# Two more expert units fetched before the output projection, the first expert product placed before half of the shared down product, and mixer waits and row spreads rearranged

### Which function is being tuned?

```python
h = layer_norm(x, ln_in_g, ln_in_b)
proj = h @ w_in[l] + b_in[l]
(conv_in, r_q, r_f, r_i, r_g, a_q, a_c, i_q, i_k, i_w, gate_in) = jnp.split(proj, split_points, axis=-1)
y_conv = conformer_conv(conv_in, ...)      # depthwise conv, LayerNorm over 512 channels, silu, projection
y_rnn = hgrn2(r_q, r_f, r_i, r_g, ...)     # gated recurrence, rms_norm per head, gate, projection
y_att = dsa_attention(a_q, a_c, i_q, i_k, i_w, ...)   # top-64 latent attention, 8 heads, projection
merged = g[:, :, 0] * y_conv + g[:, :, 1] * y_rnn + g[:, :, 2] * y_att
h = layer_norm(DEEPNORM_ALPHA * h + merged @ w_out[l], ...)
# channel mixer: 32 experts, top 4 of each token, and one shared expert
a, u = jnp.split(jnp.einsum('td,edf->tef', xb, w_gu), 2, axis=-1)
hh = jax.nn.silu(a) * u * gates[..., None]
routed = jnp.einsum('tef,efd->td', hh, w_dn)
a_s, u_s = jnp.split(xb @ ws_gu, 2, axis=-1)
y_ffn = routed + (jax.nn.silu(a_s) * u_s) @ ws_dn
h = layer_norm(DEEPNORM_ALPHA * h + y_ffn, ...)
```

### Which lines change?

Units 2 to 5 are all fetched once s_ot is up, ahead of the first half of w_out; before, units 2 and 3 were. Units 2 and 3 go to a new place, the second half of the token list xT, which is now stored slot by slot instead of channel block by channel block. The units behind them move up by two places, so that unit 16 is now the one in the place of the shared down weights. The copies into xT write with a stride of 8 elements, and GpSimd's copies out of it read with that stride. On TensorE, add_residual(1) stands before the second gather, shared_down(0) after it, and shared_down(1) after up(0). In the mixer several waits stand later or are gone, and the two reciprocal roots are spread over rows by transposes of a broadcast column instead of a product of ones with a diagonal that VectorE built.

```diff
-        xT = area(XT, KD, SLOTS_ALL)
+        xT = area(XT, SLOTS_ALL, KD)
+        early = pool[:, XT + 2 * UNIT:XT + 4 * UNIT]
...
+        def unit_place(p, j):
+            u = 6 * p + j
+            if u in (2, 3):
+                return NUNIT + u - 2, 0
+            n = u if u < 2 else u - 2
+            return n % NUNIT, n // NUNIT
...
             k, g = 4 * (n % 2) + 2 * half, n // 2
-            return xT[:, k:k + 2, g * SEQ:(g + 1) * SEQ]
+            return xT[:, g * SEQ:(g + 1) * SEQ, k:k + 2].rearrange("p s k -> p k s")
...
                     sp.wait_ge(s_ot, 1)
                     load_unit(0, 2)
                     load_unit(0, 3)
+                    load_unit(0, 4)
+                    load_unit(0, 5)
...
-            for u in (*range(4, 12), 15, 12, 13, 14, *range(16, 6 * NPAIR)):
+            for u in (*range(6, 14), 17, 14, 15, 16, *range(18, 6 * NPAIR)):
                 p, j = divmod(u, 6)
-                if u < NUNIT:
-                    if u == 15:
+                if u < NUNIT + 2:
+                    if u == 17:
                         sp.wait_ge(s_turn, free_at[15])
-                    elif u == 14:
+                    elif u == 16:
                         sp.wait_ge(s_sdn, 1)
                     elif u % 2 == 0:
-                        sp.wait_ge(s_turn, free_at[16 + (u - 4) // 2])
+                        sp.wait_ge(s_turn, free_at[16 + (u - 6) // 2])
                 else:
-                    p_out, j_out = divmod(u - NUNIT, 6)
+                    p_out, j_out = divmod(u - NUNIT - 2 * (u < NUNIT + 4), 6)
...
-            sp.wait_ge(s_gh, 2 * (NPAIR - 2))
+            sp.wait_ge(s_dn, 2 * (NPAIR - 2))
...
                     pool_e.tensor_copy(xw[p % 2][:, :, e * CAP:(e + 1) * CAP],
-                                       xT[:, :, bass.ds(first_places[2 * p + e], CAP)]).then_inc(s_xw, 1)
+                                       xT[:, bass.ds(first_places[2 * p + e], CAP), :].rearrange("p s k -> p k s")).then_inc(s_xw, 1)
...
-                    rsqrt(crs, banks(7)[:, SEQ:SEQ + TB])
-                    diagonals(cvs[:, 0:SEQ], crs, TB).then_inc(s_cdg, 1)
+                    ask_rsqrt(crs, banks(7)[:, SEQ:SEQ + TB])
...
-                    rsqrt(rrs, banks(2)[:, 0:8])
-                    diagonals(ls, rrs, 8).then_inc(s_rdg, 1)
+                    ask_rsqrt(rrs, banks(2)[:, 0:8])
...
                 pe.wait_ge(s_pT, 1 if b == 0 else 3)
-                if b == 1:
-                    pe.wait_ge(s_oT, 1)
                 for half in range(2):
                     for s_ in range(b + 1):
-                        ins = T.matmul(banks(4 + half), c_tok_major[:, s_, :],
+                        ins = T.matmul(banks(4 + 2 * b + half), c_tok_major[:, s_, :],
...
+                if m == 0:
+                    pe.wait_ge(*src_ready)
                 feat(banks(t % 2)[:, SEQ:2 * SEQ], slot(item, 4, D), m * P, src=src, nk=4).then_inc(s_turn, 1)
-            pe.wait_ge(s_aT, 1)
-            pe.wait_ge(s_oT, 2)
             level(0)
...
-                    pe.wait_ge(s_cdg, 1)
-                    T.matmul(banks(7)[:, SEQ:2 * SEQ], ones, cvs[:, 0:SEQ], start=True, stop=True).then_inc(s_csp, 1)
-            pe.wait_ge(s_cT2, 1)
+                    pe.wait_ge(s_pout, POW_CONV)
+                    for b in range(TB):
+                        ins = T.transpose(banks(7)[:, SEQ + b * P:SEQ + (b + 1) * P], crs[:, b:b + 1].to_broadcast((P, P)), ident)
+                    ins.then_inc(s_csp, 1)
...
-                    pe.wait_ge(s_rdg, 1)
-                    for z in range(2):
-                        ins = T.matmul(banks(4 + z), ones, ls[:, 512 * z:512 * z + 512], start=True, stop=True)
+                    pe.wait_ge(s_pout, POW_RNN)
+                    for n in range(8):
+                        ins = T.transpose(banks(4, 2)[:, n * P:(n + 1) * P], rrs[:, n:n + 1].to_broadcast((P, P)), ident)
                     ins.then_inc(s_rsp, 1)
-            pe.wait_ge(s_ot, 1)
...
             gather(0)
             pe.wait_ge(s_sh, 1)
-            arrived(pe, I_SDN)
-            w_sdn = slot(I_SDN, 2, D)
-            shared_down(0)
+            add_residual(1)
             pe.wait_ge(s_xa, 1)
             pe.wait_ge(s_xv, 1)
             gather(1)
             find_slot_info(0)
-            add_residual(1)
-            shared_down(1).then_inc(s_sdn, 1)
+            arrived(pe, I_SDN)
+            w_sdn = slot(I_SDN, 2, D)
+            shared_down(0)
             for p in range(NPAIR):
                 up(p)
+                if p == 0:
+                    shared_down(1).then_inc(s_sdn, 1)
```

More of the change, by code:

```diff
@@ L161, in build @@
         v_tok = part(1024).rearrange("p (b n) -> p b n", b=TB)
-        gate_tmp = part(512).rearrange("p (a t) -> p a t", a=2)
         ri_bias = part(512)
@@ L167, in build @@
         dw = part(4 * TAPS).rearrange("p (c k) -> p c k", c=4)
+        part(120)
+        gate_tmp = part(512).rearrange("p (a t) -> p a t", a=2)
         def hd(t, i):
@@ L215, in build @@
         XT = EXTRA + 2 * SLOT
-        xT = area(XT, KD, SLOTS_ALL)
+        xT = area(XT, SLOTS_ALL, KD)
+        early = pool[:, XT + 2 * UNIT:XT + 4 * UNIT]
         at = XT + KD * SLOTS_ALL
-        rw = area(at, KD, NE)
-        hid = area(at, F_E)
-        silu_e = area(at + F_E, F_E)
+        token_of = [exact_area("token_of0", at, SEQ),
+                    exact("token_of1", [P, SEQ], consts_at + 4 * P)]
+        silu_e = area(at + SEQ, F_E)
         logit_parts = silu_e
-        token_of = [exact_area("token_of0", at + 2 * F_E, SEQ),
-                    exact("token_of1", [P, SEQ], consts_at + 4 * P)]
-        assert at + 2 * F_E + SEQ <= POOL_F
+        rw = area(at + SEQ + F_E, KD, NE)
+        hid = area(at + SEQ + F_E, F_E)
+        assert at + SEQ + 2 * F_E <= POOL_F
         ffn_gain, ffn_bias = extra[:, SLOT:SLOT + D], extra[:, SLOT + D:SLOT + 2 * D]
@@ L240, in build @@
         s_con = sem("consts_loaded"); s_lm = sem("level_masks_loaded")
-        s_w = [sem(f"weights_in_slot{i}") for i in range(WSLOTS)]; s_un = [sem(f"expert_weights_in_units{2 * i}and{2 * i + 1}") for i in range(NUNIT // 2)]
+        s_w = [sem(f"weights_in_slot{i}") for i in range(WSLOTS)]; s_un = [sem(f"expert_weights_in_units{2 * i}and{2 * i + 1}") for i in range(NUNIT // 2 + 1)]
         s_h0 = sem("h_block0_ready"); s_h = sem("h_block1_ready"); s_hTp = sem("hT_in_psum"); s_hT = [sem("hT_block0_ready"), sem("hT_block1_ready")]
@@ L253, in build @@
         s_conv = sem("conv_ready"); s_mean = sem("conv_mean_ready"); s_sqr = sem("conv_squares_ready")
-        s_cdg = sem("conv_rstd_diagonal"); s_csp = sem("conv_rstd_spread")
+        s_csp = sem("conv_rstd_spread")
         s_cen = sem("conv_centred"); s_var = sem("conv_var_ready"); s_cn = sem("conv_normed")
@@ L266, in build @@
         s_on = sem("rnn_o_in_psum"); s_osq = sem("rnn_o_squares_ready"); s_ms = sem("rnn_ms_ready")
-        s_rdg = sem("rnn_rstd_diagonal"); s_rsp = sem("rnn_rstd_spread")
+        s_rsp = sem("rnn_rstd_spread")
         s_ot = sem("rnn_oT_ready")
@@ L332, in build @@
                  + [ring[:, UNIT * i:UNIT * (i + 1)] for i in (8, 9, 10, 11, 0, 1, 2, 3, 4, 5, 6, 7)])
+        def unit_place(p, j):
[4 more added lines that the diff above has]
+            return n % NUNIT, n // NUNIT
         def unit(p, j):
-            return UNITS[(6 * p + j) % NUNIT]
+            at_u, _ = unit_place(p, j)
+            return UNITS[at_u] if at_u < NUNIT else early[:, (at_u - NUNIT) * UNIT:(at_u - NUNIT + 1) * UNIT]
         def units_arrived(eng, p, j):
-            u = 6 * p + j
-            eng.wait_ge(s_un[u % NUNIT // 2], 32 * (u // NUNIT + 1))
+            at_u, n = unit_place(p, j)
+            eng.wait_ge(s_un[at_u // 2], 32 * (n + 1))
         gu_d = w_expert_gu[0].rearrange("e (k p) n -> e p k n", p=P)
@@ L368, in build @@
         minus_half = small[:, 56:57]
+        POW_CONV, POW_RNN = 4, 5
         ssq, crs = small[:, 12:14], small[:, 14:16]
@@ L407, in load_unit @@
             def load_unit(p, j):
-                dst, sem_in = unit(p, j), s_un[(6 * p + j) % NUNIT // 2]
+                dst, sem_in = unit(p, j), s_un[unit_place(p, j)[0] // 2]
                 if j < 4:
@@ L671, in _ @@
                     ins = nc.scalar.copy(oT_att[:, 4 * half:4 * half + 4, b * P:(b + 1) * P],
-                                         banks(4 + half).rearrange("p (h t) -> p h t", h=4))
+                                         banks(4 + 2 * b + half).rearrange("p (h t) -> p h t", h=4))
                 ins.then_inc(s_oT, 1)
@@ L1035, in merge @@
                     V.tensor_tensor(merged[:, m, :], merged[:, m, :], gate_tmp[:, n % 2, :], ALU.add).then_inc(s_mg, 1)
-            def diagonals(dst, cols, n):
-                return V.tensor_tensor(dst.rearrange("p (n t) -> p n t", n=n), consts[:, 0:1, :].to_broadcast((P, n, P)),
-                                       cols.rearrange("p (n o) -> p n o", o=1).to_broadcast((P, n, P)), ALU.mult)
```

(26 more changed lines are left out.)

### What did one profiled run look like?

How to read it: one execution, slowest core, us unless ns; L and a number is a source line. 1 busy time by engine, 2 the same in 40 slices (tenths; PEclk the granted TensorE clock), 3 DMA queues, 4 the chain that set the end, 5 groups by cost and what they waited for, 6 DMA issues and landing times.

```text
span 605.9 us, 7588 instructions
## 1 busy us (share of the span) xinstructions
PE 586.0 (97%) x3074; PEld 386.4 (64%) x3074; DVE 269.3 (44%) x589; ACT 116.5 (19%) x223; POOL 41.3 (7%) x70
## 2 busy tenths in 40 slices
PE   8999999998999999999999999999999999999983
PEld 6888888846788898888854874544443333334331
DVE  3327999869777831311123563333322222222116
ACT  4221111661411330000001210111111111111110
POOL 4111000000000001000001101101010000011000
PEclk9999999999999999999999999999999999999997
DMA  8996844234300049279065645999999999999991
GB/s 285 390 382 227 282 160 175 80 138 138 140 1 2 1 143 361 80 242 363 2 248 196 251 140 215 376 393 393 393 392 394 394 394 395 394 394 394 394 371 73
DMA packets 66055, 154.27 MB, mean 255 GB/s; under 512 B 2430, under 2 KB 3716, under 8 KB 66020
## 3 DMA queue, kind: packets, MB, share of 16 engines
q1 hardware_dynamic: 63956, 147.91, 66.0%
q0 software_dynamic: 1488, 4.62, 2.4%
q10 hardware_dynamic: 576, 1.25, 0.6%
HBM read 152.70 MB, written 1.06 MB: 254 GB/s over the span
## 4 chain that ended last, share of the span: by engine, by line
PE 84%; DVE 6%; ACT 3%; DMA 2%; SPq 2%; POOLq 1%; issue 1%; POOL 0%; DVEq 0%; ACTq 0%
PE ps L1295 36%; PE ps L1618 17%; PE ps L1634 8%; PE ps L1303 5%; PE ps L1605 5%; DMA ring<-in_w_expert_gu 2%; PE ps L1586 2%; PE ps L1533 2%; PE ps L1308 1%; SPq L410 1%; PE ps L1446 1%; POOLq L533 1%; PE ps L1417 1%; ACT pool L643 1%; PE ps L1594 1%
## 5 line engine op out<-in xcount | busy, mean ns | idle before, releaser
L1295 PE MATMUL ps<-hT,ring 128*128 128x256 f32 x864 | 192.6, 380 | 0.3 <-DVEq L978 0.3
L1295 PEld LDWEIGHTS ps<-hT,ring 128*128 128x128 f32 x864 | 163.0, 190 | 24.1 <-issue 2.2
L1618 PE MATMUL ps<-ring,hT 128*64 128x512 f32 x384 | 85.3, 593 | 2.8 <-DMA ring<-in_w_expert_gu 2.8
L1618 PEld LDWEIGHTS ps<-ring,hT 128*64 128x64 f32 x384 | 28.0, 137 | 57.8 <-issue 53.8
L1220 DVE SCALAR_TENSOR_TENSOR pool<-pool,ps 128x256 f32<-128x256 f32 x16 | 7.7, 481 | 101.1 <-ACT pool L744 101.1
L1233 DVE TENSOR_TENSOR y_low<-ps,y_high 128x512 fp32r<-128x512 f32 x32 | 22.1, 691 | 60.6 <-ACT y_high L751 60.6
L925 DVE SCALAR_TENSOR_TENSOR pool<-pool 128x256 f32<-128x256 f32 x120 | 47.8, 481 | 0.3
L1295 PE MATMUL ps<-pool,ring 128*128 128x256 f32 x192 | 45.3, 379 | 0.0
L1634 PE MATMUL ps<-ring,consts 128*64 128x512 f32 x192 | 43.8, 598 | 0.4 <-ACT consts L748 0.4
L1295 PEld LDWEIGHTS ps<-pool,ring 128*128 128x128 f32 x192 | 36.5, 190 | 5.0
L1033 DVE SCALAR_TENSOR_TENSOR pool<-pool,ps 128x256 f32<-128x256 f32 x16 | 6.7, 421 | 67.9 <-ACT pool L697 67.9
(11 more groups left out here) (285 smaller groups left out, 606.7 us busy)
## 6 DMA issues: line engine op xcount, KB each, us to landing
ring<-in_w_expert_gu SPq DMA_DIRECT2D x48, 1024.0 KB, 14.4
ring<-in_w_in SPq DMA_DIRECT2D x14, 2048.0 KB, 15.0
ring<-in_w_expert_dn SPq DMA_DIRECT2D x24, 1024.0 KB, 13.8
pool<-in_w_expert_gu SPq DMA_DIRECT2D x16, 1024.0 KB, 11.7
pool<-in_w_expert_dn SPq DMA_DIRECT2D x8, 1024.0 KB, 13.8
ring<-in_w_out SPq DMA_DIRECT2D x2, 2048.0 KB, 14.7
ring<-in_w_att_proj SPq DMA_DIRECT2D x1, 2048.0 KB, 7.6
ring<-in_w_conv_proj SPq DMA_DIRECT2D x1, 2048.0 KB, 7.5
```

The source lines that it names most:

```text
L1295: ins = T.matmul(dst, w[:, k, c0:c0 + m], src[:, k, :], start=(k == 0), stop=(k == nk - 1))
L1618: ins = T.matmul(banks(2)[e * CAP:(e + 1) * CAP, :], xw[p % 2][:, k, e * CAP:(e + 1) * CAP], w[:, k % 4, :], start=(k == 0), stop=(k == KD ...
```

### What were the times without the change?

| what | value |
|---|---|
| median of 3 runs | 608.22 us (607.47 to 609.5) |
| the profiled execution | 607.97 us, its span 605.9 us |
| granted TensorE clock, mean | 0.993 |
| TensorE busy | 586.0 us (97%) |
| VectorE, ScalarE, GpSimd busy | 269.3, 116.5, 41.3 us |
| bytes moved | 154.27 MB, mean 255 GB/s |
| TensorE busy from 430 to 550 us | 120 of 120 us |
| bytes per second from 400 to 580 us | 393 to 394 GB/s |
| bytes per second from 345 to 350, 350 to 355 us | 13, 11 GB/s |
| bytes per second from 355 to 360, 360 to 365, 365 to 370 us | 339, 74, 48 GB/s |
| GpSimd reads the first places into registers (L533) | 356.3 to 366.2 us |
| first and last gather before the first up (L1586) | 355.26 to 357.2 us, 360.24 to 362.6 us |

### Did it help?

About level: a run takes 0.39% more time than it did.

The changed kernel took 610.38 us (median of 10 runs, 608.82 to 611.96), the kernel before 607.71 us (10 runs, 606.40 to 609.50). The ratio is 1.0039, with a 95% interval of 1.0027 to 1.0050: slower by 0.39%, or 2.4 us. (The ratios of this document compare all executions and not the two medians, which lie 2.7 us apart.) The profiled execution of the changed kernel took 609.01 us (span 606.5 us), against 607.97 us (605.9 us).

The account below looks back on a forecast made before the run. TensorE was taken to bound the kernel up to the first expert product, then the weight stream. The stream's 3.7 us later minus the mixer's 3.6 us earlier came to about nothing: 608.3 us, range 605.2 to 611.3.

Parts of the forecast that it names:

- The mixer gives 3.6 us: Mixer: two ScalarE waits (1.3 and 1.1 us) vanish and the reciprocal roots' spread shrinks from 1.72 us; about 3.6 us earlier.
- The first up is set by GpSimd and not by TensorE: First expert up: released by GpSimd's copy, following VectorE's routing, so work moved behind it does not make it start earlier.
- its price of 2.5 us more idle: Before the first up: TensorE idles some 2.5 us more, with half of the shared down (3.60 us) added behind it.
- The two units fetched ahead are paid back by the later start of the stream: Weight stream: two units come early, but the queue stands until shared_down(1) ends at 378.3 us, with 77 units to go.
- the term for the experts: Experts' weight stream: 77 units of 2.72 us from 378.3 us bring the last up to 587.8 us, 3.7 us later.
- the sentence on the way to slower: Strongest slower case: strided reads double GpSimd's first two copies (1.3 us more), mixer keeps half its gain; 611.3 us, slower 0.30.
- half of the mixer's gain lost: Second part of the slower case, in the mixer: it keeps only half of its 3.6 us gain; 611.3 us with slow copies.

### Why the forecast's range held the time, and where its sum missed the loss

The changed kernel took 2.4 us more (610.38 against 607.71 us, ratio 1.0039). The main cause is the place of shared_down(1), the second half of the shared down product, behind the first up of the experts. With that half alone put back in front of the first up, and everything else of the change kept, the kernel took 604.18 us (ratio 0.9944), so its place costs 5.8 us (0.0095 x 607.3). This outweighs what the mixer gives, 3.3 us (604.28 us with the mixer part alone against 607.28 us, a ratio of 0.9946). Prefetch and list layout add nothing to the mixer part while shared_down(1) stands in front (604.18 against 604.28 us).

**The mixer gives 3.6 us: right.** The forecast took two waits of 1.3 and 1.1 us, and spreads by transposes that halve 1.72 us. The traces of the changed kernel and the kernel before show 3.9 us between the start of the mixer's changed part and its end, the runs with the mixer part alone 3.3 us. The two waits and the large spread (1.72 to 0.87 us) make 3.3 of the 3.9 us; where the rest comes from was not parted. The Trainium skill, in Perfetto Trace Analysis, section Transposes, asks for real transposes in place of products, as they skip the arithmetic; the 0.87 us of eight transposes against 1.72 us of the two wide products agree.

**The first up is set by GpSimd and not by TensorE: right; its price of 2.5 us more idle came out partly by luck.** GpSimd reads the 32 first places into registers, and the first up follows its two copies. With only the new order around the first up, the first up began 1.4 us earlier than before (366.48 against 367.89 us), and 1.2 us of this were there long before, at 100.77 against 101.97 us; so the order moved it by 0.2 us at most. In the changed kernel TensorE paused for 2.82 us instead of 0.33 us in front of the first up, and 3.63 us of products stood behind it; the forecast had said 2.5 us more and 3.60 us. But 0.8 of these 2.5 us are the strided copies, and TensorE also waited 1.5 us in front of the second gather, which the forecast did not have: its idle time grew by 4.0 us in all.

**The two units fetched ahead are paid back by the later start of the stream: the right result, for a reason too narrow.** A unit is 1 MB of expert weights, and each pair of experts has six. The forecast counted units from the restart of the stream: 77 from 378.3 us, against 78 from 371.58 us. In the changed kernel this held: from 374.62 to 584.75 us the stream took 2.73 us for each of 77 units. But the restart behind shared_down(1) is not the only gate. Two places are free at half of the first up, two more at its end in the kernel before (the changed kernel holds units 2 and 3 where nothing is fetched again), and the next one only when the first down has ended. So units 0 to 19 are out by then in both kernels, and the extra lead is used up, since unit 20 waits for the end of the first down whatever was fetched before. From the issue of unit 20 to the start of the last half of up it was nearly the same in all kernels but one ("mixer part alone", "layout alone" and "order alone" are the kernel before with only the mixer's changes, the slot by slot token list, or the new order around the first up; "order put back" has shared_down(1) in front of the first up again; "unit 16 fetched later" issues it behind units 18 and 19; "pause filled" has products of no use in front of the first up):

| kernel | unit 20 goes out, us | last half of up begins, us | difference, us |
|---|---|---|---|
| before | 381.73 | 584.11 | 202.4 |
| mixer part alone | 376.77 | 579.75 | 203.0 |
| layout alone | 383.50 | 585.22 | 201.7 |
| changed | 381.57 | 584.80 | 203.2 |
| changed, order put back | 378.86 | 579.72 | 200.9 |
| changed, unit 16 fetched later | 383.05 | 583.92 | 200.9 |
| changed, pause filled | 382.15 | 584.66 | 202.5 |
| order alone | 383.75 | 592.49 | 208.7 |

Where the difference is least, the queue had run empty before unit 20; only with the order alone does a backlog add more than 3 us. Fetching unit 16 behind units 18 and 19, so that the stream restarts at 369.05 instead of 374.62 us, gave 1.5 us (2.1 us beside executions with a like clock) where a gate at the restart alone would have given about 4; the stream stood still again until the first down had ended. The two units were not worth nothing everywhere: with neither prefetch nor layout nor mixer part the new order cost 10.0 us (617.31 against 607.28 us), in the changed kernel 5.8 us.

**The step that failed is the term for the experts, mis-sized at 3.7 us: it measured 5.7 us** (2.4 us of loss and the mixer's 3.3). The forecast set its 3.7 against the mixer's 3.6 and came to about nothing, 0.1 us. Two things were left out of the sum.

- The strided copies. They stood in the sentence on the way to slower, as 1.3 us, and not in the sum. From the start of GpSimd's first copy to the end of its second passed 2.13 us instead of 1.36 us, so they are 0.8 us of the pause in the changed kernel. The first down waited 0.88 instead of 0.45 us for ScalarE. The layout alone cost 1.2 us (608.83 us, ratio 1.0019). The Trainium skill, GPSIMD Engine Reference, section 7 (Performance pitfalls for Q7 kernels), says that a read with a step of over 8 bytes costs half as much again per element. Here the step is 32 bytes and the copy went from 640 to 1189 ns, 1.86 times, which is more than the page's figure.
- TensorE's clock. The forecast priced the pause as idle time only. With the pause filled by products whose result is thrown away, the ratio went from 1.0039 to 1.0016, 1.4 us back. In the one profile that has the fall, of the changed kernel with unit 16 fetched later, the first up took 8.70 us instead of 7.09 us, 1.6 us longer. For the changed kernel itself only the mean clocks say so: an estimate from these rows is that 1.6 us lost in some 606 us lower the mean by 0.003, as from 0.996 to 0.993. The Trainium skill, TensorE: Matmul & The Clock Gate, section What's actually happening, names 1.2 GHz as the level after idling and 2.4 GHz as that of a busy engine; the granted clock of 0.80 to 0.86 over stretches of 5 us agrees with a part of each spent at the lower level. The profiled execution of the changed kernel had no such fall (1.00 around the first up, 609.01 us). It lies 1.4 us below the median, and its trace alone explains only a part of the loss.

With 0.8 and 1.4 us the term is an estimated 5.9 us, against 5.7 measured. That the range held the time is partly luck: its upper end, 611.3 us, was made of the slow copies, which came, and of half of the mixer's gain lost, which did not come; the clock, which the forecast did not have, took its place.

What stays open: how much of the 5.8 us goes through the late first down, and how much through the 3.6 us that were added behind the first up as such. The clock's loss is in it. In the first down both meet, and no run parted them. Nor does any run show the prefetch without the new layout. The run with shared_down(1) put back kept the residual's sum in front of the second gather and shared_down(0) behind it, so what these two moves do by themselves was not measured.

### What carries over to other kernels?

A fetch ahead is worth the places that are free again at the next gate of the stream, not the number of units fetched (here two more units gave nothing with shared_down(1) in front of the first up, 604.18 against 604.28 us): look for the moment at which both versions have the same units out. Work moved behind a product helps only if that product was waiting for TensorE; if another engine releases it, the move makes a pause in front and a delay behind, and here it also held back the buffer that the next load needed. Price a pause of TensorE with the clock that may fall behind it, and look at the clock of all executions, since a single profile can miss it.

### What did the runs show of the hardware that was not expected?

- A pause of 2.82 us, after 1.5 us of waiting that ended some 6 us earlier, went with a lower granted clock in some executions and not in others: the mean clock of the changed kernel was 0.994 or more in 3 of 10 executions (608.82 to 609.01 us) and 0.991 or 0.993 in the rest (609.70 to 611.96 us). With unit 16 fetched later it was 0.992 in 11 of 11. With only the new order on the kernel before, and a pause of 2.19 us, it was 0.995 at 616.2 and 616.3 us, and 0.992 at 618.3 and 618.9 us. Five products of 128x256 in the pause kept it up in 12 of 12 (0.994 to 0.996). The pause is not all: with shared_down(1) put back there was none in front of the first up, and two of four executions still had 0.993 (604.45 and 604.58 us, against 603.73 and 603.91 us at 0.996).
- A step of 32 bytes between float32 elements in SBUF went with slower copies on all three engines: ScalarE's PSUM-to-SBUF copy of 128x512 went from 0.59 to 1.13 us, VectorE's from 0.69 to 1.15 us (median), GpSimd's SBUF-to-SBUF copy from 0.64 to 1.19 us. The Trainium skill, SBUF — State Buffer, section Door 1: The DMA port swizzle, speaks of 16-byte lines and of a penalty for an access that crosses to another line; with 32 bytes every element does, and the rows agree in direction.
